# Weight stream of a one-layer decoder kernel on eight cores: issued by GpSimd with a limit of two blocks under way, and one transfer for own rows, constants and parameters

**Profiler page.** How to read it: one execution, slowest core, us unless ns; L and a number is a source line. 1 busy time by engine, 2 the same in 40 slices (tenths; PEclk the granted TensorE clock), 3 DMA queues, 4 the chain that set the end, 5 groups by cost and what they waited for, 6 DMA issues and landing times.

```text
span 802.1 us, 7172 instructions; the slowest of 8 cores (796.4 to 802.1 us)
## 1 busy us (share of the span) xinstructions
PE 680.0 (85%) x2842; PEld 282.3 (35%) x2842; DVE 88.2 (11%) x195; ACT 71.1 (9%) x137; POOL 0.2 (0%) x4
## 2 busy tenths in 40 slices
PE   2889999979779999999699887787777789778886
PEld 1333223323227863534333222222222253224554
DVE  1202100302005650101010000000000001000000
ACT  1003001302004320101210000000000000000000
POOL 0000000000000000000000000000000000000000
PEclk9888888877777888888688877878877777787876
DMA  8999999999999999999999999999999999999993
GB/s 254 330 333 328 334 336 337 335 330 338 334 338 344 336 339 328 343 337 342 335 343 341 335 342 337 340 341 339 341 341 338 337 345 339 337 342 339 335 332 137
DMA packets 20771, 264.96 MB, mean 330 GB/s; under 512 B 2434, under 2 KB 2818, under 8 KB 3716
## 3 DMA queue, kind: packets, MB, share of 16 engines
q1 hardware_dynamic: 20304, 263.99, 97.5%
q10 hardware_dynamic: 436, 0.53, 0.3%
HBM read 263.99 MB, written 0.52 MB: 330 GB/s over the span
## 4 chain that ended last, share of the span: by engine, by line
DMA 51%; PE 42%; SPq 4%; issue 1%; DVE 1%; ACT 1%; DVEq 0%; ACTq 0%
DMA ring<-weights 51%; PE bank L425 9%; PE bank L400 9%; PE bank L593 6%; PE bank L477 4%; SPq L350 3%; PE bank L742 3%; PE bank L412 2%; PE bank L483 2%; PE bank L463 2%; PE bank L458 1%; PE bank L576 1%; PE bank L670 0%; SPq L358 0%; PE bank L726 0%
## 5 line engine op out<-in xcount | busy, mean ns | idle before, releaser
L425 PE MATMUL bank<-ring,x_t 128*64 128x512 f32 (+1 forms) x960 | 248.6, 678 | 57.7 <-DMA ring<-weights 50.6
L425 PEld LDWEIGHTS bank<-ring,x_t 128*64 128x64 f32 x960 | 86.3, 163 | 210.4 <-issue 203.9
L742 PE MATMUL bank<-ring,hid_t 128*64 128x256 f32 (+1 forms) x528 | 104.8, 555 | 22.2 <-DMA ring<-weights 21.6
L400 PE MATMUL bank<-ring,x_t 128*64 128x512 f32 x256 | 75.5, 748 | 15.9 <-DMA ring<-weights 15.9
L742 PEld LDWEIGHTS bank<-ring,hid_t 128*64 128x64 f32 x528 | 48.7, 163 | 77.0 <-issue 66.3
L400 PEld LDWEIGHTS bank<-ring,x_t 128*64 128x64 f32 x256 | 23.4, 164 | 66.2 <-issue 66.2
L477 PE MATMUL bank<-ring,x_t 128*64 128x512 f32 x128 | 35.4, 705 | 0.0
L593 PE MATMUL bank<-w_hi,mem_hi 128*128 128x512 f32 x64 | 29.7, 464 | 1.7 <-DVE w_lo L1075 1.7
L400 PE MATMUL bank<-ring,merged_t 128*64 128x512 f32 x112 | 29.9, 700 | 0.4 <-ACT merged_t L771 0.4
L593 PE MATMUL bank<-w_hi,mem_lo 128*128 128x512 f32 x64 | 28.3, 442 | 0.0
L593 PE MATMUL bank<-w_lo,mem_hi 128*128 128x512 f32 x64 | 28.2, 441 | 0.0
(11 more groups left out here) (186 smaller groups left out, 296.4 us busy)
## 6 DMA issues: line engine op xcount, KB each, us to landing
ring<-weights SPq DMA_DIRECT2D x116, 2048.0 KB, 43.3
ring<-weights SPq DMA_DIRECT2D x14, 1024.0 KB, 40.5
mem_rows<-mem_rows SPq DMA_DIRECT2D x2, 1024.0 KB, 42.6
ring<-weights SPq DMA_DIRECT2D x3, 512.0 KB, 31.5
x_halo<-x_halo SPq DMA_DIRECT2D x1, 1024.0 KB, 16.6
h<-x_own SPq DMA_DIRECT2D x1, 512.0 KB, 6.6
ring<-weights SPq DMA_DIRECT2D x2, 256.0 KB, 26.5
out_folded<-y SPq DMA_DIRECT2D x2, 128.0 KB, 2.1
```

Source lines behind the costliest of these rows:

```text
L400: mm = nc.tensor.matmul(banks[c][half * T:half * T + T, :], left, slot(n)[:, col:col + BANK], start=first, stop=last)
L425: mm = nc.tensor.matmul(bk[half * T:half * T + T, 0:width], left(k), slot(n)[:, col:col + width], start=k == 0, stop=k == KT - 1)
L742: mm = nc.tensor.matmul(bank[bk][half * T:half * T + T, 0:width], hid_t[:, k, :], slot(n)[:, col:col + width], start=k == 0, stop=k == FT - 1)
```

**Timings so far.**

| what | value |
|---|---|
| time before, median of 3 runs | 803.45 us (802.26 to 804.42) |
| the profiled execution: its own time; span of its slowest core | 803.66 us; 802.1 us |
| spans of the 8 cores | 796.4 to 802.1 us |
| TensorE busy | 680.0 us (85% of the span) |
| VectorE, ScalarE, GpSimd busy | 88.2, 71.1 and 0.2 us |
| moved by DMA | 264.96 MB, mean 330 GB/s |
| chain that ended last | DMA 51%, TensorE 42%, SyncE's queue 4% |

**Reference program.**

```python
def reference(x, mem, g_mix, w_in, conv_w, sinks, w_attn_o, w_conv_o, w_out,
              g_xattn, g_mem, w_xq, w_xkv, w_xo, g_ffn, w_gate_up, w_down, g_final):
    h = x                                     # (1, 512, 2048), float32
    for l in range(DEPTH):                    # DEPTH = 1
        n = rms_norm(h, g_mix[l])
        z = n @ w_in[l]
        ...                                   # q, k, v, cb, cc, ch, ga, gc = columns of z
        y_attn = sliding_window_sink_attention(q, k, v, sinks[l]) @ w_attn_o[l]
        y_conv = gated_short_conv(ch, cb, cc, conv_w[l]) @ w_conv_o[l]
        merged = jax.nn.sigmoid(ga) * y_attn + jax.nn.sigmoid(gc) * y_conv
        h = h + merged @ w_out[l]
        mem_n = rms_norm(mem, g_mem[l])
        h = h + memory_cross_attention(rms_norm(h, g_xattn[l]), mem_n, w_xq[l], w_xkv[l], w_xo[l])
        h = h + swiglu(rms_norm(h, g_ffn[l]), w_gate_up[l], w_down[l])
    return rms_norm(h, g_final)
```

**Change tried.** All weight transfers move from SyncE to GpSimd. A block, from the third on, also waits until the block two ahead of it has fully landed, so that at most two blocks (four slots) are under way; the very last block has no such wait. Own rows, constants and parameters are one tensor of 128 rows in HBM and one tile in SBUF, loaded by one transfer that SyncE issues first; the halo rows follow at once on the same queue, and the memory rows once the halo is transposed and slot 1 has been used. The transfers that ScalarE issued for constants and parameters are gone, and their two semaphores with them.

```diff
+PARAMS = 4 * KT + QH + TAPS * CT
+FIRST = -(-(D // 2 + CONSTS + PARAMS) // 16) * 16
+FLIGHT = 2
...
-        h = put("h", [P, D // 2])
+        lead = put("lead", [P, FIRST])
...
+        h, consts, params = lead[:, 0:D // 2], lead[:, D // 2:D // 2 + CONSTS], lead[:, D // 2 + CONSTS:D // 2 + CONSTS + PARAMS]
...
         @block.sync
         def _(sp):
-            sp.dma_start(h[:, :], x_own_d).then_inc(s_x, 16)
-            for n in range(0, SLOTS, PER):
-                if n >= RING:
-                    for i in range(PER):
-                        sp.wait_ge(*used(n + i - RING))
...
-                sp.dma_start(ring[:, n % RING:n % RING + PER, :].rearrange("p a w -> p (a w)"), stored(n)
-                             ).then_inc(s_loaded[n % RING // PER], 16)
-                if n == 0:
-                    sp.dma_start(x_halo[:, :], x_halo_d).then_inc(s_halo, 16)
-                if n == RING:
-
-                    sp.wait_ge(s_haloT, 4)
-                    for mt in range(MT):
-                        sp.dma_start(mem_rows[mt][:, :], mem_d[mt]).then_inc(s_mem[mt], 16)
+            sp.dma_start(lead[:, :], lead_d).then_inc(s_x, 16)
+            sp.dma_start(x_halo[:, :], x_halo_d).then_inc(s_halo, 16)
+
+
+            sp.wait_ge(s_haloT, 4)
+            sp.wait_ge(*used(1))
+            for mt in range(MT):
+                sp.dma_start(mem_rows[mt][:, :], mem_d[mt]).then_inc(s_mem[mt], 16)
...
+        @block.gpsimd
+        def _(pool):
+            for n in range(0, SLOTS, PER):
+                if n >= RING:
+                    for i in range(PER):
+                        pool.wait_ge(*used(n + i - RING))
+                if FLIGHT * PER <= n < SLOTS - PER:
+
+                    pool.wait_ge(*loaded(n - FLIGHT * PER + PER - 1))
+                if SLOTS - ENDING <= n < SLOTS - PER:
+                    for i in range(PER):
+                        pool.dma_start(slot(n + i), stored(n)[:, SLOT * i:SLOT * i + SLOT]
+                                     ).then_inc(s_single[n + i - (SLOTS - ENDING)], 16)
+                    continue
+                if n == SLOTS - PER:
+                    for (a, first, k), signal in zip(LAST_PIECES, s_last):
+                        lo, hi = (SLOT // 4 * i for i in (first, first + k))
+                        pool.dma_start(slot(n + a)[:, lo:hi], stored(n)[:, SLOT * a + lo:SLOT * a + hi]).then_inc(signal, 16)
+                    continue
+                pool.dma_start(ring[:, n % RING:n % RING + PER, :].rearrange("p a w -> p (a w)"), stored(n)
+                             ).then_inc(s_loaded[n % RING // PER], 16)
...
         @block.scalar
         def _(act):
-            act.dma_start(consts[:, :], consts_d).then_inc(s_consts, 16)
-            act.dma_start(params[:, :], params_d).then_inc(s_params, 16)
```

More of the change, by code:

```diff
@@ L118, in given @@
         return nc.dram_tensor(name, shape, F32, kind="ExternalInput").ap()
-    x_own_d = given("x_own", [P, D // 2])
+    lead_d = given("lead_rows", [P, FIRST])
     x_halo_d = given("x_halo", [HALO, D])
     mem_d = given("mem_rows", [MT, P, D])
-    consts_d = given("consts", [P, CONSTS])
-    params_d = given("params", [P, 4 * KT + QH + TAPS * CT])
     g_final_d = given("g_final_halves", [2, D // 2 + P])
@@ L201, in build_program @@
         xo_t = over("xo_t", "conv_halo", 0, [P, XH, T])
-        consts = put("consts_s", [P, CONSTS])
-        params = put("params_s", [P, 4 * KT + QH + TAPS * CT])
         rope_tmp = over("rope_tmp", "v_t", 0, [P, 4, QH, HALF])
@@ L241, in build_program @@
         s_mem = [sem(f"mem_loaded{i}") for i in range(MT)]
-        s_consts = sem("consts_loaded")
-        s_params = sem("params_loaded")
         s_gfin = sem("g_final_loaded")
@@ L430, in row @@
                 return x_t[:, k, :]
-            pe.wait_ge(s_consts, 16)
             pe.wait_ge(s_x, 16)
@@ L975, in _ @@
             nc.vector.memset(k_t[:, :, HALO:KEYS - T], 0.0).then_inc(s_pads, 1)
-            dve.wait_ge(s_consts, 16)
+            dve.wait_ge(s_x, 16)
             nc.vector.tensor_tensor(pairs[:, :].rearrange("p (a t) -> p a t", a=2),
@@ L981, in _ @@
                                     ident[:, T:P].unsqueeze(1).broadcast_to([P, 2, T]), ALU.add).then_inc(s_pairs, 1)
-            dve.wait_ge(s_params, 16)
             row_tiles(0, bank[0:2], g_mix)
@@ L1255 @@
                             + [np.repeat(sink, T, axis=0)] + [by_tile(taps[i]) for i in range(TAPS)], axis=1)
-    params = np.ascontiguousarray(params)
+    fill = np.zeros((P, FIRST - D // 2 - CONSTS - PARAMS), np.float32)
     sides = np.repeat(np.eye(2, dtype=np.float32), T, axis=1)
@@ L1263 @@
         in_maps.append({
-            "x_own": np.ascontiguousarray(fold(rows[T * c:T * c + T])),
+            "lead_rows": np.concatenate([fold(rows[T * c:T * c + T]), constants(T * c), params, fill], axis=1),
             "x_halo": np.ascontiguousarray(padded[T * c:T * c + HALO]),
-            "mem_rows": memory, "consts": constants(T * c), "params": params, "g_final_halves": last,
+            "mem_rows": memory, "g_final_halves": last,
             "weights": weights,
```

**Outcome.** The edit cost 1.4% of the run time.

The change made the kernel slower: 814.81 us (median of 6 runs, 809.82 to 818.99) against 803.55 us, a ratio of 1.0138 (95% interval 1.0112 to 1.0164). The forecast was 797 us and faster.

A forecast was written before the change was run, and what follows sets the result against it. The prediction took the weight stream to bound the kernel. Start 0, tail 0, no gaps and about -7 us from a better rate gave 797 us, range 781 to 822; faster 0.50, within 0.3% 0.17, slower 0.33.

The forecast's parts named there:

- The weight stream bounds the kernel: From the halo stage on, DMA engines busy at share 1.00, 333 to 339 GB/s; early gains of TensorE or other queues worth nothing.
- The start is worth nothing: At 2 to 20 us, one wide transfer for three may give back 1 us, GpSimd's later first issue may take it: 0.
- GpSimd's issuing costs nothing: Weight issues moved to GpSimd: a later first issue may take back the start's 1 us; no other cost was counted.
- The tail: From the last waited-for weights to the end: 16 us, mostly matmuls, untouched by the change: 0.
- no gaps: Under the limit, two blocks under way leave a full block, 6.2 us, to cover the completion and next issue.
- What remains is the rate: Over the weight stream: 342 in place of 339 GB/s, 265 MB in 775 in place of 782 us, about -7 us.
- The strongest way to the other side: At gated blocks, early engines run dry: 0.3 us for each of some 120, 36 us, 839 us; slower in all 0.33.

**Why the prediction was wrong.**

The main cause of the measured outcome is the limit of two blocks under way. The kernel before with that one wait added took 815.56 us, ratio 1.0150 (1.0117 to 1.0182), as much as the whole change (814.81 us against 803.55, ratio 1.0138, 1.0112 to 1.0164); the whole change without the limit took 803.35 us, ratio 0.9997. The limit makes the packets slower (819 ns at most in place of 787 for 16 KB, 60 to 140 us) and hardly makes the engines idle (about 1 us more per core): the stream fell from 333 to 322 GB/s between 44 and 142 us and from 335 to 322 between 142 and 240 us, with the DMA share at 1.00 before and after in both.

Point by point:

- *The weight stream bounds the kernel; TensorE's early start, granted clock and idling are worth no time.* Right. TensorE's busy time fell from 680 to 635 us and the mean granted clock of the slowest core rose from 0.787 to 0.863, while the kernel got slower. The chain of waits went from 51% DMA and 42% TensorE to 94% DMA. That shift is no cause: with a full queue the stream had hidden behind TensorE's work in the chain, and its share of 1.00 had told all along that it was the limit. The Trainium skill, HBM Reference, section Specifications (TRN2), puts a core's share of HBM at about 358 GB/s when both cores of a pair stream. The traces stay under that: with every core streaming, the slowest core of the kernel before levels off near 340 GB/s, and the slowest core with a limit of three, on another chip, at 341 to 345.
- *The start is worth nothing.* Right. With the one transfer for own rows, constants and parameters alone the kernel took 803.65 us, ratio 0.9995. From 2 to 20 us the stream moved 277 GB/s in place of 280.
- *GpSimd's issuing costs nothing.* Right. Without the limit the ratio was 0.9997, though one issue took GpSimd 0.53 us against 0.33 us on SyncE. The Trainium skill, DMA: Bandwidth & Descriptors, section Issuing engine by pattern, holds that transfers from SyncE or ScalarE are generally faster; for blocks of 2 MB no run here shows a difference.
- *The tail, 16 us from the last waited-for weights to the end, is untouched.* As a time between these two events this is wrong; that it gave no net gain is partly luck, since the last packet came later. The stretch from the last weights that TensorE waited for to the end shrank from 16.2 to 8.3 us, since the engines now end together: before, the slowest core's stream fell to 198 GB/s from 786 to 790 us and 40 GB/s from 790 to 794 us, after it ran at 326 to 338 GB/s until 804 us. Counted from the last packet of weights, the tail was 8.9 us before and 7.3 after. That packet ended at 793.2 us before and at 804.7 after; so the stream, not the tail, set the new time. Ending together gave back some 4 us of what the slower packets cost (an estimate: 793.2 us less the 789 at which the slowest core's last 1.0 MB, moved from 786 us on, would have landed at 339 GB/s).
- *While one of the two blocks completes and the next is issued, the other still has 6.2 us to run: no gaps.* Right: about 1 us of idling was added per core.
- *What remains is the rate, and shallower queues, split by GpSimd, may run at 342 in place of 339 GB/s: -7 us.* This is the step that failed, in its sign. It was an estimate with no row behind it: the differences between 333 and 339 GB/s in the trace of before show that the rate varies, and not which way the change would move it. On the slowest core it fell to 322 to 337 GB/s between 44 and 735 us, and the limit alone made the kernel 1.0150 times as long, about 12 us more. Neither half of the reason held. Shallower queues gave no gain at any depth (ratios 0.9995 with three blocks, 1.0007 with four), and GpSimd's issuing without a limit left the time as it was (0.9997).
- *The strongest way to the other side: early engines run dry while the wait for the slowest holds the next issue.* The side was right and the limit was the place, but not this mechanism. Its 0.3 us for each of some 120 blocks, 36 us, had no row behind it; the idling added is about 1 us in all. The loss was in packets of 789 to 819 ns in place of 778 to 787 (60 to 140 us), with all engines at work.

What the runs show of the mechanism: the loss appears with two blocks under way (1.011 to 1.015, on two chips, from GpSimd and from SyncE) and is gone with three (0.9995) and four (1.0007). In the slow kernels the 16 engines of a core finish a block within 2 to 3 us; in the others they drift to 5 to 10 us. Slow packets go with engines in step, and even in the kernel before packets were slower early (778 to 787 ns at a spread of 2.9 to 4.1 us) than late (769 to 773 ns at 6.2 to 9.8 us). That this is the cause is argued and not shown: late in the changed kernel packets took 773 to 779 ns at a spread of only 2 us. Staying in step is thus not enough by itself. Filling of 512 bytes behind each row, which changes the distances between rows in HBM, gave 1.0068 (1.0045 to 1.0091) beside 1.0111 (1.0065 to 1.0157) on the same chip, with overlapping intervals, and 1.0101 (1.0057 to 1.0146) on a third chip: undecided, and the loss is not gone with it on either. How the streams of different cores stand to each other wasn't tried, though neighbouring cores were often slow together. So that the limit of two costs the time is shown; why packets take longer under it stays open.

**What to carry to other kernels.**

A queue can be too shallow without ever running dry. Where a stream is limited by bandwidth, compare its GB/s at equal DMA share before and after, not its gaps. Here three blocks of 2 MB under way were as good as seven and two cost 1.1 to 1.5%, so a limit on transfers under way wants its own run one step deeper before anything else is blamed.

When the metric is the slowest core, look at the spread of the cores too, and over several executions: in the profiled pair 4 of 9.9 us were cores that had come apart, over all executions about 2 of 11.

**What was not expected of the hardware.**

- With a deep queue the engines of one core drift apart over the run, from 2 to 3 us in the first 60 us to 6 to 10 us late (a block takes 6.2 us), so the last transfers end ragged: 198 and then 40 GB/s in the last 8 us. A limit of two ends this raggedness, and the loss of rate outweighs it.
- The slow stretches come and go with the run and the core: 44 to 240 us on core 0 in the changed kernel, 142 to 635 us on core 2 with SyncE and the limit, while the changed kernel's core 2 ran at 338 GB/s from 142 to 340 us. Single executions scatter more in the changed kernel (809.82 to 818.99 us in 6) than in the kernel before (800.98 to 806.54 us in 25); with SyncE and the limit all 4 lie within 815.28 to 816.38 us.
- Chips differ by more than the effect: the kernel before took 803.9 us on one and 789.5 us on two others. Only ratios on the same chip could be compared.
